# Running the context's output projection and MLP as a stream beside the latent's delta-rule scan, two scan steps of each group behind every half unit of weights

**Profile.** The page is one execution under the profiler, slowest core; times in us unless marked ns, Lnnn a source line. Parts: engine busy times, 40 slices in busy tenths (PEclk is TensorE's granted clock), DMA queues, the critical chain, the costliest instruction groups (busy, mean ns, idle before and its releaser), DMA issues.

```text
span 3410.8 us, 53769 instructions
## 1 busy us (share of the span) xinstructions
PE 3126.0 (92%) x22240; PEld 2709.2 (79%) x22240; DVE 2083.0 (61%) x2938; ACT 1424.3 (42%) x2019; POOL 289.7 (8%) x334
## 2 busy tenths in 40 slices
PE   8999999998999999899997788888999889996898
PEld 8987887897987788798775677777888767785796
DVE  5876645687876654667556667644333467585555
ACT  5455444445445544454554323323232344313444
POOL 2000000000000000000201122111000001042000
PEclk9999999999999999999998889878999999987999
DMA  9865545786966555497640000012332233400554
GB/s 262 283 191 161 169 149 170 225 268 217 275 222 178 143 176 161 159 272 246 212 143 30 2 9 3 3 51 70 95 96 95 67 87 87 136 1 21 147 179 142
DMA packets 457693, 477.58 MB, mean 140 GB/s; under 512 B 18560, under 2 KB 348480, under 8 KB 457472
## 3 DMA queue, kind: packets, MB, share of 16 engines
q1 hardware_dynamic: 435968, 398.71, 39.2%
q0 software_dynamic: 21504, 75.72, 6.7%
HBM read 473.31 MB, written 1.05 MB: 139 GB/s over the span
## 4 chain that ended last, share of the span: by engine, by line
PE 74%; DVE 15%; ACT 6%; issue 4%; DMA 1%; POOL 0%; DVEq 0%; SPq 0%; ACTq 0%; POOLq 0%
PE banks L319 20%; PE banks L321 20%; PE banks L320 20%; DVE weights_lo L305 2%; ACT weights_hi L297 1%; PE banks L4830 1%; PE banks L4055 1%; PE banks L3919 1%; DVE arena L4476 1%; PE banks L1352 1%; DVE third_weights_split L305 1%; DVE arena L1498 1%; PE banks L4149 1%; PE banks L4801 1%; DVE first_input_split L1363 1%
## 5 line engine op out<-in xcount | busy, mean ns | idle before, releaser
L305 DVE TENSOR_TENSOR weights_lo<-raw_weights,weights_hi 128x1024 fp32r<-128x1024 f32 (+3 forms) x436 | 515.0, 1183 | 384.4 <-ACT weights_hi L297 351.1
L297 ACT ACTIVATE weights_hi<-raw_weights 128x1024 fp32r<-128x1024 f32 (+3 forms) x436 | 445.0, 1023 | 585.1 <-PE banks L321 555.2
L270 DVE TENSOR_TENSOR weights_lo<-raw_weights,weights_hi 128x1024 fp32r<-128x1024 f32 x152 | 186.6, 1229 | 372.4 <-ACT weights_hi L263 184.6
L319 PE MATMUL banks<-first_input_split,weights_hi 128*128 128x256 f32 (+1 forms) x1204 | 344.6, 286 | 11.2 <-DVE weights_lo L305 4.2
L321 PE MATMUL banks<-first_input_split,weights_lo 128*128 128x256 f32 (+1 forms) x1204 | 342.3, 284 | 0.0
L320 PE MATMUL banks<-first_input_split,weights_hi 128*128 128x256 f32 (+1 forms) x1204 | 340.2, 283 | 0.0
L263 ACT ACTIVATE weights_hi<-raw_weights 128x1024 fp32r<-128x1024 f32 x152 | 160.8, 1059 | 402.5 <-PE banks L321 396.9
L305 DVE TENSOR_TENSOR third_weights_split<-raw_weights,third_weights_split 128x1024 fp32r<-128x1024 f32 (+1 forms) x192 | 229.7, 1196 | 149.4 <-ACT third_weights_split L297 127.2
L297 ACT ACTIVATE third_weights_split<-raw_weights 128x1024 fp32r<-128x1024 f32 (+1 forms) x192 | 198.6, 1035 | 234.1 <-PE banks L321 224.8
L319 PE MATMUL banks<-work_split,weights_hi 128*128 128x512 f32 (+2 forms) x792 | 275.9, 348 | 11.8 <-DVEq L2563 7.2
L320 PE MATMUL banks<-input_split,weights_hi 128*128 128x512 f32 (+2 forms) x792 | 273.6, 345 | 0.0
(11 more groups left out here) (661 smaller groups left out, 7216.6 us busy)
## 6 DMA issues: line engine op xcount, KB each, us to landing
raw_weights<-in_w_ffn_gu SPq DMA_DIRECT2D x176, 512.0 KB, 5.3
raw_weights<-in_w_in SPq DMA_DIRECT2D x144, 512.0 KB, 3.6
raw_weights<-in_mlp_w SPq DMA_DIRECT2D x128, 512.0 KB, 3.9
arena<-in_ada_w POOLq DMA_DIRECT2D x96, 512.0 KB, 5.6
raw_weights<-in_w_ffn_down SPq DMA_DIRECT2D x80, 512.0 KB, 4.3
raw_weights<-in_w_branch SPq DMA_DIRECT2D x48, 512.0 KB, 3.5
raw_weights<-in_hy_w_in SPq DMA_DIRECT2D x48, 512.0 KB, 4.2
raw_weights<-in_ssd_w_in SPq DMA_DIRECT2D x48, 512.0 KB, 3.8
```

What stands on the lines that cost most here:

```text
L270: last = v.tensor_tensor(self.w_lo[:, u % 2, :], self.raw[:, u, :], self.w_hi[:, u % 2, :].bitcast(F32), ALU.subtract)
L297: last = s.activation(hi, raw, ACT.Copy)
L305: last = v.tensor_tensor(lo, raw, hi.bitcast(F32), ALU.subtract)
L319: pe.matmul(out, left_hi, right_hi, start=start, stop=False)
```

**Timings so far.**

| what | before |
|---|---|
| time, median of 3 runs | 3412.11 us (3405.64 to 3416.12) |
| profiled execution, its own time | 3412.58 us |
| its span in the profile | 3410.8 us |
| TensorE matmul busy | 3126.0 us (92%) |
| VectorE busy | 2083.0 us (61%) |
| ScalarE busy | 1424.3 us (42%) |
| mean granted TensorE clock | 0.953 |
| HBM read | 473.31 MB |

**Reference program.**

```python
yc, sf, sb = wkv_bidir(rc, (s_zero, s_zero))       # context: forward and backward scans
yl, _, _ = wkv_bidir(rl, (sf, sb))                 # latent: from the context's states
a_lat = rwkv_output(yl, rl, r_k, ln_w, ln_b)
out_lat = jnp.concatenate([a_lat, subln(o_l, t_len)], axis=-1) @ w_out
a_ctx = rwkv_output(yc, rc, r_k, ln_w, ln_b)
out_ctx = jnp.concatenate([a_ctx, subln(o_c, l_ctx)], axis=-1) @ w_out
...
xl = xl + mod_l[2] * ol
hl = rmsnorm_2(xl, norm2_g[li]) * (1.0 + mod_l[4]) + mod_l[3]
xl = xl + mod_l[5] * (jnp.square(jax.nn.relu(hl @ mlp_w1[li])) @ mlp_w2[li])
if not last:
    xc = xc + mod_c[2] * oc
    hc = rmsnorm_2(xc, norm2_g[li]) * (1.0 + mod_c[4]) + mod_c[3]
    xc = xc + mod_c[5] * (jnp.square(jax.nn.relu(hc @ mlp_w1[li])) @ mlp_w2[li])
```

**Modification.** The context and the latent are no longer kept together from the scan on. The groups of direction 0 (`first_half`) run their four tiles and then turn into the groups of direction 1 for the latent's two tiles; the groups of direction 1 (`second_half`) run the context's two tiles alone. When the context's chunks of direction 1, the attention and its norms are issued, the kernel enters one `Stream`: `w_out`, `mlp_w1` and `mlp_w2` for the context, then the three again for the latent, with `w_out` for the latent ahead of the last 8 units of the context's `mlp_w2`. Behind every half unit each remaining scan is advanced by two steps (once in `sides`, once in `scans`), and the output, gate and modulation generators by one. Where a stretch's input is not made yet, its `ready` function advances the generators by one step at a time until it is. The three weight matrices are thus loaded and split twice, each time for 256 tokens.

```diff
--- before.py
+++ after.py
+DOWN_CUT = 24
...
+def rows_part(c, pieces, first, end, k_chunks, w_rows, late, ready=None):
+
+    w_v = w_rows.rearrange("(k p) n -> p k n", p=P)
+
+    def product(pe, banks, u, part, hi, lo):
+        k, tokens, staged = first + u, slice(part * P, (part + 1) * P), c.staged_slot(stretch.numbers[u])
+        for half in range(2):
+            columns = slice(half * BANK, (half + 1) * BANK)
+            last = c.three_products(pe, c.ps[:, 4 + 2 * part + half, :], staged[:, 0, tokens],
+                                    staged[:, 1, tokens], hi[:, 0, columns], lo[:, 0, columns], k == 0,
+                                    k == k_chunks - 1)
+        return last
+    stretch = Stretch([(w_v[:, k:k + 1, :], (1, D)) for k in range(first, end)], product, whole=True, late=late,
+                      ready=ready, pieces=pieces[first:end])
+    stretch.last_of = k_chunks - 8 - first if first == 0 else None
+    return stretch
+
...
-    def scan(g, begun):
+    def scan(g, order, begun):
...
-        for n, tile in enumerate(orders[g.d]):
-            yield from chunk(g, tile, n == 0)
+        for tile in order:
+            yield from chunk(g, tile, tile == orders[g.d][0])
 
     attend, tiles = c.attend, c.rows_chains
     attended, mixing = [], c.chains[0]
     attention = [latent_attention(c, m, n, attend[n], attended) for n in range(2)]
-
-    def outputs():
-
+    second_state = [None, None]
+
+    def first_half(q):
+        g = groups[q]
+        yield from scan(g, orders[0], chain_ends([mixing] + attend))
+        g.turn(1)
+        while second_state[q] is None:
+            yield
+        yield from scan(g, orders[1][2:], second_state[q])
+
+    def second_half(q):
+        g = groups[2 + q]
+        yield from scan(g, orders[1][:2], chain_ends([mixing] + attend))
+        second_state[q] = chain_ends([g.chain])
+
...
+    def stepped(sides):
+        for side in list(sides):
+            if side in sides and next(side, True):
+                while side in sides:
+                    sides.remove(side)
+
+    scans = [first_half(q) for q in range(2)]
+    running, context_scans, normed = attention + attention, [], None
+    ticks = 0
+    while running or context_scans or normed or ticks < STAGGER:
+        stepped(running)
+        stepped(scans)
+        stepped(context_scans)
+        if normed:
+            stepped(normed)
+        ticks += 1
+        if normed is None and not running and ticks >= STAGGER:
+            context_scans, normed = [second_half(q) for q in range(2)], [norms()]
+    scanned = chain_ends(c.scans[2:4] + tiles[0:1] + attend)
...
+    def outputs(seq, x, bank, free):
+        mine = tiles[2 * seq:2 * seq + 2]
+        order = (2, 3) if seq else (1, 0)
+        beside = [delta_rule_output(c, m, tile, tiles[tile], bonus, gain, shift, params, y_ends[tile]) for tile in order]
+        while beside:
+            stepped(beside)
+            yield
+
+        @c.block.scalar
+        def _(s):
+            for semaphore, value in free:
+                s.wait_ge(semaphore, value)
+
+        @c.block.vector
+        def _(v):
+            for semaphore, value in free:
+                v.wait_ge(semaphore, value)
+        pe_waits(free)
+        for t, ch in enumerate(mine):
+            tile = 2 * seq + t
+            feature_major(c, ch, (y_all[:, tile, :], o[:, tile, :]), x, t, bank + 2 * t)
+            yield
+
...
+    def expanded(i, x, fixed, ready):
+
+        def scalar(s, banks):
+            for b in range(2):
+                last = s.activation(hidden[i][b], c.ps[:, banks + b, :], ACT.Relu)
+            return last
+
+        def vector(v, banks):
+            for b in range(2):
+                last = v.tensor_tensor(hidden[i][b], hidden[i][b], hidden[i][b], ALU.mult)
+            return last
+        return Stretch(feature_units(w1, four_from(i * BANK)), features_times(c, x), scalar, vector, after_scalar=True,
+                       fixed=fixed, ready=ready)
...
+    context_ends = lambda: chain_ends(tiles[2:4])
+    latent_ends = lambda: chain_ends(tiles[0:2])
+
+    def drained(name):
+        while name not in made:
+            stepped(sides)
+
+    def context_output():
+        yield from outputs(1, x_main, 4, scanned)
+        made["context"] = context_ends()
+        pool_waits(made["context"])
+        for t in range(NT):
+            c.load(parked[t], a["ctx_2"][0, t * P:(t + 1) * P, :].rearrange("p (b n) -> p b n", b=2))
+        made["parked"] = 16 * c.params
+        yield from gate_of("context_out", 1, 2, cols(c.arena, 2 * HYB + 2 * D, D), 6, made["context"])
+        made["context_gate"] = True
+
+    def context_input():
+        while not outs[1].emitted:
+            yield
+        yield from modulated_pair(c, 1, parked, cols(c.arena, 2 * HYB, NT, D), x_main, cols(small, 232, NT), 4,
+                                  (c.taken_by_vector, outs[1].taken), which=1)
+        made["context_input"] = context_ends()
+
+    def latent_output():
+        for tile in (0, 1):
             while len(y_ends[tile]) < 2:
                 yield
-            yield from delta_rule_output(c, m, tile, tiles[tile], bonus, gain, shift, params, y_ends[tile])
-
-    running = attention + attention + [scan(g, chain_ends([mixing] + attend)) for g in groups[0:2]]
-    ticks, late = 0, False
-    while running:
-        for s in list(running):
-            if s in running and next(s, True):
-                running = [x for x in running if x is not s]
-                if s in attention and not any(x in running for x in attention):
-                    running.append(outputs())
-                    late = True
-        ticks += 1
-        if late and ticks >= STAGGER:
-            running += [scan(g, chain_ends([mixing] + attend)) for g in groups[2:4]]
-            late = False
-    scan_ends = chain_ends(c.scans + [mixing] + attend)
-
-    @c.block.tensor
-    def _(pe):
-        for semaphore, value in scan_ends:
-            pe.wait_ge(semaphore, value)
+        ends = chain_ends(c.scans[0:2])
+        yield from outputs(0, x_late, 0, ends)
+        made["latent"] = latent_ends()
+        yield from gate_of("latent_out", 0, 2, c.par[:, D:2 * D], 2, made["latent"] + ends)
+        yield from gate_of("context_mlp", 1, 5, c.par[:, 0:D], 0, made["latent"] + ends)
+        made["latent_gates"] = True
+        while not late_outs[1].emitted:
+            yield
+        yield from modulated_pair(c, 0, halved_tiles(c.h), cols(w, 3072, NT, D), x_main, cols(small, 236, NT), 0,
+                                  (c.taken_by_vector, late_outs[1].taken), which=1)
+        made["latent_input"] = latent_ends()
...
+    def first_ready():
+        drained("context_gate")
+        pe_waits(made["context"])
+
+    def second_ready():
+        pe_waits([gates["context_out"].made])
+
+    def input_ready():
+        drained("context_input")
+        pe_waits(made["context_input"])
...
+    outs = [projected(i, x_main, parked, "context_out", context_temp, 4 + 2 * i, (first_ready, second_ready)[i])
+            for i in range(2)]
+    ups = [expanded(i, x_main, 4 + 2 * (i % 2), input_ready if i == 0 else None) for i in range(8)]
+    downs = [rows_part(c, pieces, 0, DOWN_CUT, 4 * KD, w2, 0), rows_part(c, pieces, DOWN_CUT, 4 * KD, 4 * KD, w2, 2)]
+    late_outs = [projected(i, x_late, main, "latent_out", latent_temp, 2 * i, (late_ready, late_second_ready)[i])
+                 for i in range(2)]
+    late_ups = [expanded(i, x_main, 2 * (i % 2), late_input_ready if i == 0 else None) for i in range(8)]
+    last_down = rows_part(c, pieces, 0, 4 * KD, 4 * KD, w2, 2, last_ready)
+    ups[0].flushed, state_space = True, []
+    c.units_split = c.chunks * UNITS
+    stream = Stream(c, outs + ups + downs[0:1] + late_outs + downs[1:2] + late_ups + [last_down])
+    sides = scans + [context_output(), context_input(), latent_output(), context_sum()]
...
-    for t in (2, 3, 1, 0):
-        feature_major(c, tiles[t], (y_all[:, t, :], o[:, t, :]), (c.x_hi, c.x_lo), t, 2 * t)
-    c.split_first_weights()
-    gate.spread(4, chain_ends(tiles[2:4]))
...
-    c.gemm_token_major(range(ROWS), 2, column_chunks(a["hy_w_out_2"][0], 0), BANK, lambda i, half, s: None, add_gated,
-                       hold=gate.made)
+    stream.split_ahead(2)
+    for _ in stream.steps:
+        stepped(sides)
+        stepped(scans)
+    while sides:
+        stepped(sides)
+    c.chunks = c.units_split // UNITS
...
-        modulated_input(c, layer, 1, tiles, y4, *wide(c, tokens))
...
-        ready = c.gemm_rows(hidden, k_hidden, range(tiles), a["mlp_w2_2"][layer], c.rows_staged)
...
+    state_space = hybrid_layer(c, a, hybrid.m)
+    x = wide(c, ROWS * P)
+    mixer_input = StateSpaceInput(c, a, state_space, x)
+    modulated_input(c, 1, 0, ROWS, y4, *x, stream=mixer_input.stream)
+    ssd_mixer(c, a, y4, state_space, mixer_input)
```

(159 more changed lines are left out.)

84 lines of the change are left out of this document (37 added, 47 removed).

**Forecast.** TensorE was taken to carry the chain, with gaps in and behind the scan. A gain of 85 us less 9 for narrower products and 40 for waits gave about 36 us less: 3376 us, 8 times in 10 between 3330 and 3412.

**Effect.** New time over old: 1.0139, so slower.

The kernel became slower: 3458.15 us (median; 3457.67 to 3458.64) against 3410.52 us for the kernel before in the same comparison (3405.64 to 3416.12), ratio 1.0139 with a 95% interval of 1.0122 to 1.0157. The profiled execution spans 3456.1 us where before spanned 3410.8.

The account below looks back on a forecast made before the run.

Parts of the forecast that it names:

- the overlap: Layer 0: 864 of 1728 matmuls of w_out, w1 and w2 move beside the remaining scan, saving 85 us at best.
- narrower products: w1 goes through twice with 256 columns: 1536 matmuls take 181 us where 768 of 512 took 172, 9 us more.
- new waits: Context's outputs and modulation drained beside two scan groups, about 30 us; waits for VectorE behind half units, about 10 us.
- loading and splitting twice is hidden: Weights of the products: second load and split adds no time, VectorE being busy 17 us of 50 in the dense window.
- 30 us of gaps in the scan: Remaining scan beside the stream: costs about 150 us alone, holds 120 us of TensorE work; the 30 us get filled.
- 18 us idle and 20 us between scan and stream: First products' idle time, 18 us, and scan's end to the first w_out unit, 20 us: both mostly go.
- 20 us of clock: First products behind the scan ran at a low clock, 0.62 and 0.93 in two windows; some 20 us come back.
- drained steps: Context's outputs and modulation, drained with only two scan groups beside them: about 30 us of new waits.
- behind a half unit: Stream beside the scan: doubled scan steps leave short waits for VectorE there, about 10 us.
- The way to the other side: Mixed part: VectorE's scan work precedes weight splits, TensorE waits every unit, fewer groups run; 3440 us, slower given 0.12.

**Why the prediction was wrong.**

I forecast 36 us less and the kernel took 48 us more. The sum had a gain of 85 us for the overlap, 9 us for narrower products and 40 us for new waits.

**The main cause.** Two things together: the stretches of products got longer by about 43 us, and the overlap that was to pay for it gave next to nothing: 10 to 14 us against a kernel that runs the whole scan first in four groups and then the same narrow stream, and about 3 against the order of the kernel before. The kernel with the scan first took 3467.8 us and shows what the narrow stream costs. Between the start of its scan, which agrees with the kernel before to 0.2 us (the end of the first pair of chunks, 1958.3 and 1958.5 us), and the last mlp_w2 product (2761.4 and 2713.6 us) it lost 47.8 us: 7.7 until the first product of w_out (2301.4 against 2293.7); 43.3 in the stretches of products (24.8 + 418.8 us against 45.0 + 355.3); and 3.2 less in the gap ahead of mlp_w1 (16.4 against 19.6). The 7.7 us are of its own order, as it makes the scan's outputs behind the scan and not beside it.

**The step that failed first: "loading and splitting twice is hidden, as VectorE is busy for 17 of 50 us".** A busy share cannot show this. Before, a unit of weights served four token tiles, 24 matmuls of 224 ns, 5.4 us, and that is how long the splits of the next unit had. With two tiles a unit is 12 matmuls, 2.67 us at the rate of before. There are two buffers for split weights; when TensorE leaves one, ScalarE (1.06 us, then 0.40 us for the hidden part) and VectorE (1.23 us, then 0.42) must refill it while TensorE works on the other. That chain with its hand-overs lasts 3.03 us, and so does the unit. In the kernel before the chain was even longer, 3.44 us (2643.34 to 2646.78), and well hidden:

```profile
2643.34 1.06 ACT L263 ACTIVATE weights_hi<-raw_weights 128x1024 fp32r<-128x1024 f32 x1 [3.86 <-PE banks L321]
...
2644.31 0.61 ACT L265 ACTIVATE rows_staged<-arena 128x512 fp32r x1
...
2644.96 1.23 DVE L270 TENSOR_TENSOR weights_lo<-raw_weights,weights_hi 128x1024 fp32r<-128x1024 f32 x1 [3.62 <-ACT rows_staged L265]
...
2646.10 0.68 DVE L273 TENSOR_TENSOR rows_staged<-arena,rows_staged 128x512 fp32r<-128x512 f32 x1
```

960 matmuls of 512 columns took 247.6 us in the kernel with the scan run first (24.8 + 124.1 + 98.7), 258 ns each, where the kernel before took 219.9 for as many (192 of w_out in 45.0, 768 of mlp_w2 in 174.9): 28 us lost. With both short splits left out behind the first two units of each mlp_w2 stretch (its output is another), the changed kernel took 3434.7 us in place of 3458.2, and the last stretch 89.0 us in place of 98.4. So the length of the chain sets the rate there: that is shown, and leaving the short splits out gives back 18.5 of the 28 us. How the other 9 or so divide is not shown. Neither engine of the chain was near full: in the window from 2700 to 2750 us VectorE was busy for 25 of 50 us and ScalarE for 22.

**Narrower products: the term was 9 us, the mechanism right.** The changed kernel's dense window has 419 matmuls of 256 columns in 50 us, 119 ns each, as read from before (118). The two passes of mlp_w1 took 93.4 and 98.8 us with the scan run first, with the ramps and small gaps in them, and the one pass of before 180.2: 12 us more, so the term was too small by about 3. The rest of the 43.3 us is mostly a gap of 3.2 us ahead of mlp_w2 (2436.0 to 2439.2) that the kernel before does not have. The Trainium skill ("TensorE: Matmul & The Clock Gate", section "Back-to-back issue gap") gives columns / 2.4 + 2.5 ns as the gap of a single isolated matmul at full clock, by which an estimate is 216 ns for 512 columns and 109 for 256, and it gives about 131 ns a matmul of 512 columns for a sustained stream. The trace has 224 ns for 512 columns (223 matmuls in 50 us) and 119 for 256, which is 4% and 9% above the first figures; the 131 ns are not met here. In the window of 256 columns the weight loads filled all of the time too, 50.00 of 50 us.

**Overlap: 85 us were forecast, less 40 for the waits that it brings, so 45 in all; measured are 10 to 14 against the kernel with the scan first, and about 3 against the order of before.** The 3 are worked out from the traces: from the end of the first pair of chunks to the last product the changed kernel lost 40.0 us (1962.0 to 2757.1 against 1958.5 to 2713.6), of which the narrow stream makes 43.3. The term failed in three pieces.
- *30 us of gaps in the scan.* One chunk of a pair of groups took 44.9 us with four groups running (2136.0 to 2270.6 us in the kernel before, three chunks), and 41.0 in the kernel with the scan first, which has no outputs beside it. In the mixed part two chunks and 516 narrow matmuls took 151 us (2234.9 to 2385.9). At 118 ns the matmuls are 60.9 us, which leaves 45.1 us a chunk. The clock stood at 1.00 from 2250.5 us on and TensorE was busy for 142.7 of the 151 us, and still nothing was won. The scan's matmuls cover 74.9 us there, the dense ones 74.7 in place of 60.9, and only 7.0 us are covered by both. A narrow matmul lasts 287 ns with a spacing of 118, so short runs of them have tails. How much of the 14 us goes to the changes between stream and scan is not shown; no run isolates it. Less lay beside the scan than forecast, too: 96 wide and 516 narrow matmuls, the work of 354 wide ones, and not 864.
- *18 us idle and 20 us between scan and stream.* The two terms count some time twice: of 18.5 us idle from 2250 to 2350 us, 9.9 lie in the gap behind the scan. Both gaps of the kernel before, 23.1 us ahead of w_out and 19.6 ahead of mlp_w1, are 42.7 us, near the 38 of the forecast. They went, but the serial steps moved ahead. Only one pair of groups is left to run beside the context's output, gate and modulation. From 2141.7 to 2234.9 us one chunk and 96 wide matmuls went by: 93.2 less 21.4 (96 at 223 ns) is 71.8 us for a chunk that had cost 44.9, so 27 us were lost where the kernel before lost 42.7. For 38.6 of the 93.2 us the clock was at half. What is left, 16 us, is the overlap's gain up to there. Most of it goes again behind the scan, where the latent's outputs and gates run beside the stream: 252 narrow matmuls took 42.1 us (2385.9 to 2428.0), and at 119 ns each they are 30.0.
- *20 us of clock.* The clock gave nothing back on the whole. Before, the windows of 50 us from 2100 to 2400 were granted 0.88, 0.92, 0.83, 0.62, 0.93 and 0.90, which is 46 us short of full clock; in the changed kernel the windows from 2100 to 2750 are 51 us short (0.57, 0.92 and 0.63, and later two of 0.93). In the changed kernel TensorE ran at half clock (1.2 GHz) from 2107.1 to 2158.3 us and from 2212.9 to 2250.5. The first of these began inside a gap: TensorE stood idle for 6.34 us, up to 2111.8, waiting for a scan step of ScalarE. The second began in a gap too, of 2.86 us up to 2213.6. In the first the clock stayed low though TensorE was recorded as busy for 19.09 of the 20 us from 2120 to 2140, nearly all with thin matmuls of 64 columns. The Trainium skill ("TensorE: Matmul & The Clock Gate", section "What's actually happening") gives these two rates and names half clock the state of an idle TensorE; the trace agrees in that both falls began while TensorE was idle, and differs for the 20 us from 2120, where it has half clock on an engine recorded as busy.

The window of that half clock in the changed kernel:

```profile
core 0: us, PE busy (x) PEld busy (x) DVE busy (x) ACT busy (x) POOL busy (x), PEclk, DMA share, GB/s
2120.00:2140.00 20.00, 19.09 (x124) 17.73 (x123) 7.93 (x16) 3.33 (x9) 0.00 (x0) 0.50 0.01 1
```

The timeline of the context's modulation shows how it and the scan beside it hold each other up (changed kernel):

```profile
2216.50 0.75 DVE L2876 TENSOR_SCALAR arena<-arena,small 128x1024 f32<-128x1024 f32 x1
...
2219.48 1.97 PE L2884 MATMUL banks<-identity,arena 128*128 128x128 f32 x8
...
2224.55 1.92 PE L2884 MATMUL banks<-identity,arena 128*128 128x128 f32 x8
...
2226.56 1.90 DVE L2903 TENSOR_SCALAR arena<-banks,modulations 128x256 f32<-128x256 f32 x4 [9.30 <-PE banks L2884]
...
2236.70 1.15 DVE L2920 TENSOR_TENSOR input_split<-arena,input_split 128x1024 fp32r<-128x1024 f32 x1
```

VectorE has the normed context ready at 2217.3, and waits 9.30 us for two groups of transposes that stand behind the scan's matmuls on a TensorE at half clock.

**The new waits: 40 us, roughly right in kind.** The drained steps (the context's outputs and modulation, which the stream waits for while two scan groups run on beside them) were counted at 30 us and cost 27. But the 10 us "behind a half unit" were put in the wrong place, as far as the traces show: most of what the second step costs stands where the context's projection runs and its modulation is awaited. With one scan step behind a half unit throughout the kernel took 3446.5 us; with one step there and two behind it, 3451.3, against 3458.2 with two throughout. The projection shrank from 49 to 37 us in both, the wait behind it from 34 to 23 and 22. The 4.8 us between the two variants lie within the spread of their runs, so whether pairs of steps also cost something in the mixed part stays open.

**The way to the other side** was priced at 3440 us by way of scan work of VectorE that stands ahead of the weight splits. The side was right, the way was not the one that mattered: in the last stretch of mlp_w2, with no scan anywhere, the products are as slow (257 ns each) as in the first (260), and beside the context's mlp_w1 TensorE waited only twice for a weight split, 1.9 us in all, both times behind the scan's end (2404.0 and 2407.6 us).

**What to carry to other kernels.**

Before a wide product is cut into narrower ones, compare the time that TensorE spends on one unit of weights with the length of the chain that refills its buffer, not with the busy shares of the engines in the chain: two buffers hide a chain only while one unit lasts longer than the chain, here 5.4 us against 3.44 before and 2.67 against 3.03 after. The scan here, in which TensorE was recorded as busy for 82% of the time and more in every window of 50 us from 1950 to 2250, had nothing to give to a second stream. The gaps that could be filled were the serial steps between stages, and these need independent work beside them; this split left two scan groups of four for it, and 27 us went there. That more groups would have filled them was not run. Count matmuls in a window to see a rate; the busy share of pipelined matmuls hides a loss of 12%.

**What the runs showed of the hardware.**

- The busy time of TensorE stayed at 98% while its rate was 12% lower: 197 matmuls in 50 us with 49.24 us busy, against 223 with 50.00.
- A 256-column matmul that follows others every 118 to 119 ns is recorded at 283 to 287 ns, a 512-column one every 222 to 224 ns at 390. Short runs of them between other work covered more than the spacing makes: 74.7 us for 516 of them, which are 60.9 us at 118 ns.
- The doubled reads of weights (38 MB more from HBM) cost nothing that could be found: with the short splits left out the last stretch ran faster at 185 to 196 GB/s than the changed kernel's at 167 to 175.
- TensorE ran at half clock from 2107.1 to 2158.3 us, though recorded as busy for 19.09 of the 20 us from 2120 to 2140, with matmuls of 64 columns.
